# Token-major squares of x with accumulated sums, and inverse roots broadcast through device memory, in a hybrid encoder block on eight cores

## The diff under test

x is also loaded token-major, `x_nat`, a further megabyte a block: block 0 behind its channel-major x and the weights of F, ahead of those of I; later blocks behind their channel-major x. ScalarE squares each of the two token tiles with a summed output, in place of squares of the channel-major tile by ScalarE (GpSimd in block 0), a reduction over channel tiles by VectorE and four matmul records with a vector of ones on TensorE. The inverse roots are stored to device memory, one number at a time, and loaded again broadcast over 128 partitions, in place of four matmul records against the identity and a copy out of the bank by ScalarE. SyncE issues both transfers and waits for the store in between.

```diff
-    add(("sq", 0), ("xw", 0), ("xw", 1), ("proj", "F", 0), ("proj2", "F", 0))
-    add(("xw", 2), ("acc", 0), ("xw", 3), ("proj", "I", 0), ("ss", 0))
+    add(("xw", 0), ("xw", 1), ("proj", "F", 0), ("proj2", "F", 0))
+    add(("xw", 2), ("sq", 0), ("ss", 0), ("rsT", 0), ("xw", 3), ("proj", "I", 0))
     split("KV")
-    add(("proj2", "I", 0, 0), ("rsT", 0), ("proj2", "I", 0, 1))
+    add(("proj2", "I", 0, 0), ("proj2", "I", 0, 1))
     add(*[("fev", 0, p) for p in pairs])
     split("QA0")
     add(("iev", 0))
     split("QA1")
-    add(("proj", "KV", 0), ("proj2", "KV", 0), ("ev", "KV"), ("sq", 1), ("xs", 1, 0), ("xs", 1, 1), ("acc", 1))
+    add(("proj", "KV", 0), ("proj2", "KV", 0), ("ev", "KV"), ("xs", 1, 0), ("xs", 1, 1), ("xnload", 1), ("sq", 1))
     split("Q0")
     add(("proj", "QA", 0), ("load", "Q1"), ("proj2", "QA", 0), ("load", "G0"), ("ev", "QA"))
-    add(("proj", "KVH", 1), ("proj2", "KVH", 1), ("ss", 1), ("ev", "KVH"), ("proj", "Q", 0), ("load", "G1"))
+    add(("proj", "KVH", 1), ("proj2", "KVH", 1), ("ss", 1), ("rsT", 1), ("ev", "KVH"), ("proj", "Q", 0), ("load", "G1"))
...
         add(("proj", "F", r))
-        add(("rsT", r))
         if not last:
-            add(("xload", r + 1))
+            add(("xload", r + 1), ("xnload", r + 1))
...
         if not last:
-            add(("sq", r + 1), ("xs", r + 1, 0), ("xs", r + 1, 1), ("acc", r + 1))
+            add(("xs", r + 1, 0), ("xs", r + 1, 1), ("sq", r + 1))
         add(("proj2", "F", r))
...
         if not last:
-            add(("ss", r + 1))
+            add(("ss", r + 1), ("rsT", r + 1))
...
+    rs_rows = nc.dram_tensor("rs_rows", (ROUNDS, TT, P), F32, kind="Internal").ap()
...
+                    sp.dma_start(x_nat[:], dram["x_nat"][r]).then_inc(x_nat_loaded, 16)
                     for name in FIRST[2:]:
                         for k in range(KH):
                             load_part(name, k)
...
+            elif kind == "xnload":
+                r = step[1]
+                sp.wait_ge(squared, r)
+                sp.dma_start(x_nat[:], dram["x_nat"][r]).then_inc(x_nat_loaded, 16)
+            elif kind == "rsT":
+                r = step[1]
+                sp.wait_ge(rs_ready, POW_AT["ss", r])
+                with nc.allow_non_contiguous_dma("one number of each token"):
+                    sp.dma_start(rs_rows[r].rearrange("t p -> p t"), rs[:, r, :]).then_inc(rs_row_stored, 16)
+                if r >= 2:
+                    wait_proj_read(sp, "F" if r > 2 else "G", r - 2, 1)
+                sp.wait_ge(rs_row_stored, 16 * (r + 1))
+                sp.dma_start(rs_bc[r % 2][:], rs_rows[r:r + 1].rearrange("one t p -> one (t p)").broadcast_to([P, TB])).then_inc(rs_bc_loaded, 16)
...
-            if kind == "sq" and step[1] == 0:
-
-                for part, (k0, k1) in enumerate(FIRST_X):
-                    pool.wait_ge(first_x_loaded[part], 16)
-                    pool.tensor_tensor(x_sq[:, k0:k1, :], x_raw[0][:, k0:k1, :], x_raw[0][:, k0:k1, :], ALU.mult).then_inc(squared, 1)
...
-                act.wait_ge(acc_ready, r)
-                act.activation(x_sq[:], x_raw[s][:], ACT.Square).then_inc(squared, 1)
+            elif kind == "sq":
+                r = step[1]
+                act.wait_ge(x_nat_loaded, 16 * (r + 1))
+                if r >= 2:
+                    act.wait_ge(ms_ready, POW_AT["ss", r - 2])
+                for t in range(TT):
+                    act.activation(x_nat[:, t, :], x_nat[:, t, :], ACT.Square, scale=D ** -0.5, accum_out=square_sums[:, r % 2, t:t + 1])
+                act.drain()
+                act.sem_inc(squared, 1)
...
-                for t in range(TT):
-                    last = pe.matmul(to[:, 2 * t:2 * t + 2], acc[:, t * P:(t + 1) * P], ones[:], start=True, stop=True)
-                last.then_inc(misc_full, 1)
...
-                for t in range(TT):
-                    last = pe.matmul(to[:, t * P:(t + 1) * P], rs[:, step[1], t:t + 1].broadcast_to([P, P]), ident[:], start=True, stop=True)
-                last.then_inc(misc_full, 1)
...
-                dve.tensor_reduce(acc[:], x_sq[:].rearrange("p k t -> p t k"), AX.X, ALU.add).then_inc(acc_ready, 1)
...
             elif kind == "ss":
                 r = step[1]
-                ps = wait_misc(dve, step)
-                dve.tensor_scalar(ms[:, r % 2, :], ps[:, 0:2 * TT].rearrange("p (t two) -> p t two", two=2)[:, :, 0], 1.0 / D, EPS, ALU.mult, ALU.add).then_inc(misc_read["dve"], 1)
+                dve.wait_ge(squared, r + 1)
+                if r >= 2:
+                    dve.wait_ge(rs_ready, POW_AT["ss", r - 2])
+                dve.tensor_scalar(ms[:, r % 2, :], square_sums[:, r % 2, :], EPS, None, ALU.add)
...
                 if p == 0:
-                    wait_misc_read(dve, ("rsT", r))
+                    dve.wait_ge(rs_bc_loaded, 16 * (r + 1))
```

More of the change, by code:

```diff
@@ L266 @@
 PROJ_BANKS = {(2 * PROJ_AT[s] + g) % 4: (*s[1:], g) for s in PROJS[-2:] for g in range(2)}
-MISC_OF = {"ss": (("", "dve"),), "rsT": (("", "act"),), "att": (("", "dve"),), "kt": (("", "act"),),
+MISC_OF = {"att": (("", "dve"),), "kt": (("", "act"),),
            "ds": (("even", "dve"), ("odd", "dve")), "o": (("", "dve"),), "kT": (("", "act"),), "qT": (("", "act"),),
@@ L350, in build_in @@
     neg_half = put("neg_half", [P, 16], F32)
-    ones = put("ones", [P, 2], F32)
     own_starts = put("own_starts", [P, 2 * TB], BF16)
     block_starts = put("block_starts", [P, 2 * TB], BF16)
+    square_sums = put("square_sums", [P, 2, TT], F32)
     ms = put("ms", [P, 2, TT], F32)
@@ L372, in build_in @@
     rs_bc = [put(f"rs_bc{s}", [P, TB], F32) for s in range(2)]
-    acc = put("sq_sums", [P, TB], F32)
-    x_sq = put("x_sq", [P, KT, TB], F32)
-    junk = x_sq[:].rearrange("p k t -> p (k t)")
+    x_nat = put("x_nat", [P, TT, D], F32)
+    junk = x_nat[:].rearrange("p t d -> p (t d)")
     slot_at, w_raw, w_lo, w_hi = [], [], [], []
@@ L483, in build_in @@
     w_hi_ready, w_ready = sem("w_hi_ready"), sem("w_ready")
-    squared, acc_ready, x_hi_ready, x_ready = sem("x_squared"), sem("sq_sums_ready"), sem("x_hi_ready"), sem("x_ready")
+    squared, x_nat_loaded, rs_row_stored, rs_bc_loaded = sem("x_squared"), sem("x_nat_loaded"), sem("rs_row_stored"), sem("rs_bc_loaded")
+    x_hi_ready, x_ready = sem("x_hi_ready"), sem("x_ready")
     pj_full, half_used = sem("pj_full"), sem("first_half_used")
@@ L602, in _ @@
         pool.memset(neg_half[:], -0.5)
-        pool.memset(ones[:], 1.0)
         pool.memset(later[:], 0.0)
@@ L619, in _ @@
             kind = step[0]
-            if kind == "sq" and step[1] == 0:
-                for part, (k0, k1) in enumerate(FIRST_X):
-                    pool.wait_ge(first_x_loaded[part], 16)
-                    pool.tensor_tensor(x_sq[:, k0:k1, :], x_raw[0][:, k0:k1, :], x_raw[0][:, k0:k1, :], ALU.mult).then_inc(squared, 1)
-            elif kind == "ss":
+            if kind == "ss":
                 r = step[1]
@@ L677, in _ @@
                     act.activation(w_hi[s][:, PART[k]], w_raw[s][:, PART[k]], ACT.Copy).then_inc(first_w_hi_ready, 1)
-            elif kind == "sq" and step[1] > 0:
-                r, s = step[1], step[1] % 2
-                act.wait_ge(x_loaded[s], 16 * ((r + 1) // 2))
-                act.wait_ge(acc_ready, r)
-                act.activation(x_sq[:], x_raw[s][:], ACT.Square).then_inc(squared, 1)
+            elif kind == "sq":
[7 more added lines that the diff above has]
+                act.sem_inc(squared, 1)
             elif kind == "xs":
@@ L686, in _ @@
                 s = r % 2
+                act.wait_ge(x_loaded[s], 16 * ((r + 1) // 2))
                 for k in range(KH * half, KH * (half + 1)):
                     act.activation(x_hi[s][:, k, :], x_raw[s][:, k, :], ACT.Copy, scale=n1w[:, k:k + 1]).then_inc(x_hi_ready, 1)
[L689 to L694, removed]
             elif kind == "fev":
@@ L942, in _ @@
                 projection(step[1], step[2], int(kind == "proj2"), step[3:] or range(groups_of(("proj", *step[1:]))))
[L943 to L949, removed]
-                for t in range(TT):
-                    last = pe.matmul(to[:, 2 * t:2 * t + 2], acc[:, t * P:(t + 1) * P], ones[:], start=True, stop=True)
-                last.then_inc(misc_full, 1)
-            elif kind == "rsT":
-                to = bank_for(step)
-                pe.wait_ge(rs_ready, POW_AT["ss", step[1]])
-                for t in range(TT):
-                    last = pe.matmul(to[:, t * P:(t + 1) * P], rs[:, step[1], t:t + 1].broadcast_to([P, P]), ident[:], start=True, stop=True)
-                last.then_inc(misc_full, 1)
             elif kind == "fw":
@@ L1167, in _ @@
                         x_k = KH * c + k
-                        if x_k in FIRST_X_STARTS:
-                            dve.wait_ge(squared, FIRST_X_STARTS.index(x_k) + 1)
                         dve.wait_ge(x_hi_ready, x_k + 1)
@@ L1185, in _ @@
                 s = r % 2
-                dve.wait_ge(squared, len(FIRST_X) + r)
```

(1 more changed line is left out.)

## The program it belongs to

```python
def _rmsnorm(t, w):
    t32 = t.astype(jnp.float32)
    y = t32 * lax.rsqrt(jnp.mean(t32 * t32, axis=-1, keepdims=True) + RMS_EPS)
    return (y * w.astype(jnp.float32)).astype(t.dtype)
...
    h = _rmsnorm(x, norm1_w[layer])
    proj = h @ w_in[layer]
    qa, ka, va, qb, fb, ib, gb = jnp.split(proj, SPLIT_POINTS, axis=-1)
    ya = _swa_sink_attention(qa, ka, va, q_norm_w[layer], k_norm_w[layer], attn_sinks[layer])
    yb = _hgrn2(qb, fb, ib, gb, lower_bounds[layer], hgrn_gnorm_w[layer])
    x = x + (jnp.concatenate([ya, yb], axis=-1) @ w_out[layer]).astype(x.dtype)
    h = _rmsnorm(x, norm2_w[layer])
    gate, up = jnp.split(h @ w_gate_up[layer], 2, axis=-1)
    x = x + ((jax.nn.silu(gate) * up) @ w_down[layer]).astype(x.dtype)
```

## Baseline

| | before |
|---|---|
| median of 3 runs (lowest, highest) | 515.96 us (515.75, 571.17) |
| span of the profiled execution, slowest core | 513.7 us |
| spans of all eight cores in it | 507.9 to 513.7 us |
| TensorE busy, share of the span | 491.7 us, 96% |
| VectorE busy | 299.9 us, 58% |
| ScalarE busy | 256.3 us, 50% |
| GpSimd busy | 21.1 us, 4% |
| moved by DMA | 62.10 MB, mean 121 GB/s |

### Profiler output for the unedited kernel

One profiled execution on the slowest core, in us unless ns is written; L12 is line 12 of the kernel. 1 busy time (PEld: TensorE's weight loads), 2 busy tenths in 40 slices (PEclk: granted clock), 3 DMA queues, 4 the chain that ended last, 5 costly groups with the idle time before them and its releaser, 6 DMA issues.

```text
span 513.7 us, 8099 instructions; the slowest of 8 cores (507.9 to 513.7 us)
## 1 busy us (share of the span) xinstructions
PE 491.7 (96%) x3338; PEld 451.6 (88%) x3338; DVE 299.9 (58%) x434; ACT 256.3 (50%) x403; POOL 21.1 (4%) x34
## 2 busy tenths in 40 slices
PE   2999999989999999999999998999999999999997
PEld 0988999989898988889898887999999999999995
DVE  1686652689668287954856556856545454535402
ACT  2558543656665263657577643764444344333400
POOL 2200000000000004000000010000000000000000
PEclk9999999999999999999999999999999999999999
DMA  6995445020200202020004575544356435654002
GB/s 92 235 329 182 165 154 175 1 82 1 83 2 0 83 2 82 2 83 0 1 3 163 200 269 182 207 167 163 107 222 245 165 122 208 245 172 156 2 1 82
DMA packets 11556, 62.10 MB, mean 121 GB/s; under 512 B 1280, under 2 KB 1792, under 8 KB 4864
## 3 DMA queue, kind: packets, MB, share of 16 engines
q1 hardware_dynamic: 11520, 61.59, 35.3%
HBM read 60.54 MB, written 1.05 MB: 120 GB/s over the span
## 4 chain that ended last, share of the span: by engine, by line
issue 55%; PE 36%; POOLq 3%; DMA 2%; SPq 1%; DVE 1%; POOL 0%; ACT 0%; DVEq 0%
PE misc L872 6%; PE misc L871 6%; PE misc L870 6%; PE pj L870 4%; PE pj L871 4%; PE pj L872 4%; POOLq L614 3%; PE st_bank L870 2%; PE st_bank L871 2%; PE st_bank L872 2%; DMA x_raw<-xT 2%; SPq L563 1%; DVE x_mid L1431 1%; SPq L574 0%; POOL x_sq L624 0%
## 5 line engine op out<-in xcount | busy, mean ns | idle before, releaser
L1161 DVE TENSOR_TENSOR w_lo<-w_raw,w_hi 128x2048 fp32r<-128x2048 f32 x44 | 99.6, 2290 | 44.1 <-ACT w_hi L665 44.1
L870 PE MATMUL pj<-x_hi,w_hi 128*128 128x256 f32 x320 | 94.4, 295 | 7.6 <-DVE w_lo L1175 7.6
L871 PE MATMUL pj<-x_lo,w_hi 128*128 128x256 f32 x320 | 92.3, 288 | 0.0
L872 PE MATMUL pj<-x_hi,w_lo 128*128 128x256 f32 x320 | 92.2, 288 | 0.0
L665 ACT ACTIVATE w_hi<-w_raw 128x2048 fp32r<-128x2048 f32 x44 | 82.4, 1903 | 8.4 <-DMA w_raw<-w 8.2
L872 PE MATMUL misc<-h_hi,w_lo 128*128 128x256 f32 x256 | 72.4, 283 | 0.0
L871 PE MATMUL misc<-h_lo,w_hi 128*128 128x256 f32 x256 | 72.4, 283 | 0.0
L870 PE MATMUL misc<-h_hi,w_hi 128*128 128x256 f32 x256 | 72.4, 283 | 0.0
L870 PEld LDWEIGHTS pj<-x_hi,w_hi 128*128 128x128 f32 x320 | 63.1, 197 | 10.0 <-DVE w_lo L1175 8.9
L870 PE MATMUL pj<-w_hi,x_hi 128*128 128x512 f32 (+1 forms) x168 | 64.3, 383 | 0.7 <-DVE f_o L1204 0.7
L871 PEld LDWEIGHTS pj<-x_lo,w_hi 128*128 128x128 f32 x320 | 63.4, 198 | 0.0
(11 more groups left out here) (199 smaller groups left out, 840.1 us busy)
## 6 DMA issues: line engine op xcount, KB each, us to landing
w_raw<-w SPq DMA_DIRECT2D x44, 1024.0 KB, 6.2
x_raw<-xT SPq DMA_DIRECT2D x7, 1024.0 KB, 4.8
w_raw<-w SPq DMA_DIRECT2D x16, 256.0 KB, 9.5
x_mid<-x_own SPq DMA_DIRECT2D x1, 1024.0 KB, 4.8
y<-x_mid SPq DMA_DIRECT2D x4, 256.0 KB, 2.2
x_raw<-xT SPq DMA_DIRECT2D x3, 256.0 KB, 9.7
n2w<-n2w SPq DMA_DIRECT2D x1, 512.0 KB, 5.6
x_raw<-xT SPq DMA_DIRECT2D x2, 128.0 KB, 8.0
```

What stands on the lines that cost most here:

```text
L870: pe.matmul(to, still[0], moving[0], start=start, stop=False, skip_group_check=True)
L871: pe.matmul(to, still[0], moving[1], start=False, stop=False, skip_group_check=True)
L872: return pe.matmul(to, still[1], moving[0], start=False, stop=stop, skip_group_check=True)
L1161: dve.tensor_tensor(w_lo[s][:], w_raw[s][:], w_hi[s][:].bitcast(F32), ALU.subtract).then_inc(w_ready, 1)
```

## A guess before measuring

TensorE, busy for 96% of the span, was taken to set the time. The sum was 516.0 + 13 + 2.5 - 6.3 = 525, with the likeliest case put at 523.5 us, range 514 to 531.

## Measured

The edit cost 26.4% of the run time.

The changed kernel takes 667.37 us as the median of five runs (651.94 to 680.58), the kernel before 517.52 us in the five beside it. The ratio is 1.264, 95% interval 1.259 to 1.268: slower by a quarter. Runs in which one die was held back are left out of the ratio; the two others of the changed kernel are 651.94 and 653.38 us, and the variants are compared with these, their own runs of that kind standing in brackets. The profiled execution spans 651.3 us on its slowest core, 137.6 us more than the 513.7 us before.

A forecast was written before the change was run, and what follows sets the result against it.

The forecast's parts named there:

- The calls taken off TensorE: TensorE: 16 small calls fewer at about 0.45 us each; the fourteen after block 0 save 6.3 us.
- Block 0 pays 13 us: Block 0: roots' store and load queue behind weights and x, roots at about 52.3; TensorE stands still about 13 us.
- the slow pace: Block 0, after the wait: a matmul every 0.22 us instead of 0.12 for some 5 us, 2.5 us more.
- Two transfers of 2.2 us each: Block 0: store and load of the roots take some 2.2 us each, as the small stores of y took.
- Later rounds have most of a round for the trip: Rounds after block 0: the roots' trip through device memory has most of a round, so nothing is added.
- The strongest way to the other side: Block 0: store not held behind queued loads, roots near 42, only 3 us lost, about 512 us; no separate chance given.

## Looking back

### Why the prediction was wrong

The prediction put the likeliest case at 523.5 us, within 514 to 531, from 13 us of waiting and 2.5 us of slow pace in block 0 against 6.3 us of calls saved. The changed kernel took 652 us at its fastest, the time that is compared in what follows. Slower was the right direction, but block 0, for which it was forecast, holds only 24.1 of the 137.6 us between the two profiled spans.

The main cause of the measured loss: the inverse roots were stored as 256 separate 4-byte writes into one kilobyte of device memory. They were sent in under 2 us, but the store and the load behind it took 24 us together, against 6 us with a store in one piece, and the next x, queued behind them, crept in meanwhile: it landed after 17.7 us instead of 4.8. That closed a loop once in each round: roots, store, x, ScalarE in order before x, TensorE's banks not emptied, and so the next roots late. Rounds went from 29.3 to 46.7 us. The number that shows it: in a kernel whose load reads rows of x in place of the roots, the time was 639.94 us with the 256 writes side by side and 528.47 us with the same writes 512 bytes apart. With a store in one piece (a row of constants for the roots) and the changed kernel's own load it was 532.21 us against 652.

Point by point:

- **The calls taken off TensorE are worth 0.45 us each, 6.3 us after block 0.** Right in kind, small beside the rest. With the roots spread by TensorE again and only the token-major squares kept, the kernel took 511.41 us, 1.2% below the kernel before: eight calls fewer at 0.45 us are 3.6 us, and 5.0 us of TensorE's waits between 50 and 275 us went away as well, less a new wait of 4.87 us in block 0, behind the extra megabyte.
- **Block 0 pays 13 us for a store and a load behind the queued weights, and then runs at the slow pace for 5 us.** The mechanism was right and the size depends on the store. TensorE waited 24.1 us in the changed kernel and 11.0 us in the kernel that stores one piece. The slow pace came as forecast. In the stretch from 67.8 to 72.7 us, after that idle time, the granted clock was 0.50, that is 1.2 of 2.4 GHz, with TensorE busy all the time, and matmuls started every 0.21 us; from 73 us on it was 1.00 and they started every 0.12 us.
- **Two transfers of 2.2 us each, by the landing time of the stores of y.** This step failed. The stores of y move 256 KB each; a store of 1 KB as 256 single numbers is another thing, and I had its shape in the diff. It held SyncE for 8.5 us in the round from 155 us on and for 20.6 us in block 0 (8.1 us there with the store in one piece and 13.9 us with the numbers 512 bytes apart, so part of it is the queued weights), and the load behind it landed after 14.3 us as a median. No row of the profile before could give its price; but an unpriced transfer that is on the path of every round called for a rival of its own with a chance, not for the price of the nearest other one.
- **Later rounds have most of a round for the trip, and nothing is added there.** This step failed too, and it cost the most, about 113 of the 137.6 us between the two profiled spans (all but the 24.1 of block 0; the pace lost after idle times is in it, and what the removed calls gave back is taken off). Two things were missed. The trip was weighed only against the use of the roots, and not against what stands behind it in the same queue, which is the next x. And ScalarE works in order, so that its wait for x also holds the copies that empty TensorE's banks. Even with the store in one piece, 8.4 us of TensorE's waits for ScalarE were left in the rounds.
- **The strongest way to the other side, 512 us, if the store isn't held behind the queued loads.** It looked to the wrong side: the danger was less what stood ahead of the store than the store itself and what stood behind it.

The Trainium skill, "DMA: Bandwidth & Descriptors", under "Specifications", puts the smallest transfer for line rate at 512 B and says that below it there is a read-modify-write. The runs agree only in part: 4-byte writes with 512 bytes to themselves took 1.6 us for all 256, so smallness alone did not cost the 18 us, and sharing the place did. The same page, under "Anatomy of one DMA — SWDGE (gpsimd) path", says of transfers issued by GpSimd that the semaphore can fire only when the last byte is confirmed in the target memory, and that this "can cause a surprisingly long delay especially when the write target is HBM". The traces show the same for SyncE's store: with the load of other rows its packets were sent within 2.1 us and SyncE went on 18.2 us after the issue.

### What to carry to other kernels

Before a value goes through device memory, count the writes and look where they land. A transposed store of single numbers into one small row was the slowest form here: 8.5 us in the changed kernel, with the load behind it creeping as well, and 18.2 us with the load of other rows. With 512 bytes from one number to the next it took 1.6 us, and as one contiguous piece 1.2 us. Then ask not only when the value is needed, but what is queued behind the transfer, and which engine waits in order for that: a small slow transfer in the queue that feeds the next block is paid for in every round, here with 17 us. And even a quick trip had its price: 532.21 us with the store in one piece, against 511.41 us with the roots spread by TensorE.

When the profile blames a load for its landing time, look at what was issued ahead of it. Here both x (17.7 us) and the broadcast (14.3 us) looked slow, and both were quick (7.2 and 4.8 us) once the store before them was.

### What the runs showed of the hardware

- Beyond the 6 us of store and load with one piece, 256 writes of 4 bytes into one kilobyte took about 18 us and 128 writes of 8 bytes into the same kilobyte about 8 us. A store of 256 times 4 bytes at a pitch of 512 bytes took 1.6 us. All eight cores ran the same program; whether one core alone would pay as much was not tried.
- Behind such writes, loads in the same queue crept: with x issued right behind the store, packets of 8 KB passed at 1 to 5 a us for some 20 us, though the store's own packets had all been sent. Why reads of other memory are held stays open, and whether another issuing engine's queue would escape was not tried.
- In the changed kernel SyncE's wait ended after 8.5 us and the load of the same kilobyte landed after 14.3; with the load reading other rows, the wait took 18.2 us and the load 2.5. The sums, 22.8 and 20.7 us, are nearly the same. What moves the time from one to the other stays open.
- 128 partitions reading the same kilobyte are not slow in themselves: 4.8 us against 2.5 us for 128 different rows.
